# Down stage of a fused decoder layer: reordered stores and loads, eight sums moved to the mixer, norm turns among the last copies

## The diff under test

The last five stores of the up stage are issued in two groups, three of them behind the load of block 6 and two behind that of block 7 (before: all five behind block 6). The first four rows of x are loaded at blocks 9, 11, 13 and 15 instead of 7, 8, 10 and 11; r21 at blocks 15 to 25 instead of 9 and 14 to 23. Eight of the conditioning sums (those at q = 29, 31, 32, 56, 58, 60, 62 and 64) leave the down stage, with four of its five tile loads; the mixer does 40 sums instead of 32, at more places in heads 1 to 3. For unit 0's norm, turns start at q = 74 instead of 69, no low is done before the last block, and the remaining turns and lows stand between the copies of the last product. `w_high` of the first value weights moves ahead of four of the highs.

```diff
-UP_TILES, MID_TILES = 48, 2 * KT
+UP_TILES, MID_TILES = 48, 20
-DOWN_ADA_AT = [*range(4, 10), 25, 27, 29, 31, 32, 56, 58, 60, 62, 64]
+DOWN_ADA_AT = [*range(4, 10), 25, 27]
-    return ups, {21: [51], 23: [52], 26: [53], 32: [54], 36: [55]}
+    return ups, {21: [51]}
-X_LOADS = {7: 0, 8: 1, 10: 2, 11: 3, 24: 4, 27: 5, 30: 6, 33: 7}
-R21_LOADS = {9: 0, **{13 + j: j for j in range(1, FB)}}
+X_LOADS = {9: 0, 11: 1, 13: 2, 15: 3, 24: 4, 27: 5, 30: 6, 33: 7}
+R21_LOADS = {15 + j: j for j in range(FB)}
+LAST_G_STORES = {6: ("B22", "T1", "T3"), 7: ("T2", "T4")}
...
-    MID_KEYS += [("k", _h, n, 0) for n in range(1, NU)] if _h >= 2 else [("k", 1, 2, 0)] if _h else []
-    MID_KEYS += [("wq", _h), ("wu", _h)] if _h else []
+    MID_KEYS += [("k", _h, n, 0) for n in range(NU)] if _h else []
+    MID_KEYS += [("wq", _h), ("wu", _h), ("vm", _h, 7)] if _h else []
...
                     g_load(q)
-                    if q == DS:
-                        for o in ("B22", "T1", "T3", "T2", "T4"):
-                            g_store(NF - 1, o)
+                    for o in LAST_G_STORES.get(q, ()):
+                        g_store(NF - 1, o)
...
-                    if q >= 71:
-                        high(act, 0, q - 71)
+                    if q >= 74:
+                        high(act, 0, q - 74)
                     if q == 74:
                         w_high(act, "wk", 0)
-                for k in range(6, KT):
-                    high(act, 0, k)
+                high(act, 0, 3)
                 w_high(act, "wv", 0)
                 for e in range(4, KT):
+                    high(act, 0, e)
                     act.wait_ge(*x_evac(8 * 6 + 4 + e - 4 + 1))
                     square(e, 1)
...
-                        if h == 2 and n == 2:
+                        if h == 2 and n == 1:
                             act.wait_ge(*cond_in(64))
...
                     for pos in range(8):
+                        if n == 6 and pos:
+                            low(dve, 0, pos)
+                            if pos + 3 < KT:
+                                turn(dve, 0, pos + 3)
...
-                    if q >= 72:
-                        low(dve, 0, q - 72)
-                    if q >= 69:
-                        turn(dve, 0, q - 69)
+                    if q >= 74:
+                        turn(dve, 0, q - 74)
                 w_low(dve, "wk", 0)
-                for k in range(5, KT):
-                    low(dve, 0, k)
+                low(dve, 0, 0)
+                turn(dve, 0, 3)
                 evacuate(6)
...
-                        for n in range(1, NU):
+                        for n in range(NU):
                             mid_turn("k", h, n, 0)
                         conv_k(h)
                         conv_q(h)
                         mid_turn("wq", h)
                         mid_turn("wu", h)
+                        mid_turn("vm", h, 7)
```

## The program it belongs to

```python
ada = (silu(c) @ w_ada + b_ada).reshape(B, 9, D)        # shifts, scales, gates; D = 1024
h = modulate(rmsnorm(x, g_ffn1), sh1, sc1)
a, b = split(h @ w_ffn1_in);  x = x + 0.5 * gt1 * ((silu(a) * b) @ w_ffn1_out)   # D_FF = 2816
h = modulate(rmsnorm(x, g_mix), sh2, sc2)
x = x + gt2 * token_mixer(h)                            # z = h @ w_in, 4 heads, conv, state, w_out
h = modulate(rmsnorm(x, g_ffn2), sh3, sc3)
x = x + 0.5 * gt3 * swiglu(h, w_ffn2_in, w_ffn2_out)
y = modulate(rmsnorm(x, g_final), shf, scf)             # shf, scf = silu(c) @ w_ada_final
```

## Where the time went without the edit

| | before |
|---|---|
| median of 3 runs | 1304.8 us (1300.4 to 1305.45) |
| profiled execution | 1301.11 us; span of the slowest core 1299.3 us, of all cores 1291.9 to 1299.3 us |
| mean granted TensorE clock of a core | 0.975 to 0.983 |
| busy share of the span | PE 94%, DVE 68%, ACT 32%, POOL 3% |
| chain that ended last | PE 79%, DVE 8%, DMA 8%, ACT 2%, issue 2% |
| a conditioning sum in the mixer (L913) | 1309 ns mean, 32 of them |
| TensorE's waits, 520 to 810 us | 12.2 us for the low part of a block (5 times, longest 7.2), 3.0 us for unit 3 of the norm |

### One profiled run, no edit

One profiled execution on the slowest core, in us unless ns is written; L12 is line 12 of the kernel. 1 busy time (PEld: TensorE's weight loads), 2 busy tenths in 40 slices (PEclk: granted clock), 3 DMA queues, 4 the chain that ended last, 5 costly groups with the idle time before them and its releaser, 6 DMA issues.

```text
span 1299.3 us, 23628 instructions; the slowest of 8 cores (1291.9 to 1299.3 us)
## 1 busy us (share of the span) xinstructions
PE 1219.8 (94%) x9797; PEld 1183.2 (91%) x9797; DVE 880.0 (68%) x1586; ACT 421.5 (32%) x723; POOL 42.6 (3%) x43
## 2 busy tenths in 40 slices
PE   2788999999999999899999899999999999999997
PEld 1587999999999999899999798988989989889997
DVE  4695899999999998668988888744454455250003
ACT  4642222232232323343444534442241331320001
POOL 0000000000000000000011121030000000000000
PEclk9789999999999999999999999999999999999999
DMA  8707376765676656998764633746445646799910
GB/s 269 237 33 202 112 167 162 181 156 165 154 174 166 167 159 170 255 286 224 195 158 115 169 92 109 214 124 164 131 156 153 187 164 154 232 341 295 330 59 18
DMA packets 67147, 227.39 MB, mean 175 GB/s; under 512 B 8408, under 2 KB 9560, under 8 KB 54368
## 3 DMA queue, kind: packets, MB, share of 16 engines
q1 hardware_dynamic: 67040, 225.88, 61.7%
HBM read 202.76 MB, written 23.09 MB: 174 GB/s over the span
## 4 chain that ended last, share of the span: by engine, by line
PE 79%; DVE 8%; DMA 8%; ACT 2%; issue 2%; SPq 1%; DVEq 0%; ACTq 0%
PE ps L2275 19%; PE ps L2276 19%; PE ps L2277 19%; PE ps L2292 13%; PE ps L2587 3%; DMA dw_raw<-in_down_stream 2%; DMA ada_raw<-in_ada_stream 2%; PE ps L2481 2%; DMA g_ops<-g_t 2%; DMA r<-in_down_stream 1%; DMA mid_raw<-in_ada_tiles 1%; PE ps L2471 1%; DVE dw_lo L1766 1%; ACT x L1228 0%; DVE op_lo L878 0%
## 5 line engine op out<-in xcount | busy, mean ns | idle before, releaser
L2275 PE MATMUL ps<-x_hi_T,op_hi 128*128 128x258 f32 x704 | 199.7, 284 | 6.5 <-DVE u L1721 3.5
L2276 PE MATMUL ps<-x_lo_T,op_hi 128*128 128x258 f32 x704 | 199.7, 284 | 0.0
L2277 PE MATMUL ps<-x_hi_T,op_lo 128*128 128x258 f32 x704 | 198.2, 282 | 0.0
L2275 PE MATMUL ps<-dg_hi,dw_hi 128*128 128x258 f32 x616 | 177.1, 287 | 14.0 <-DVE dg_lo L1768 12.2
L2276 PE MATMUL ps<-dg_lo,dw_hi 128*128 128x258 f32 x616 | 175.8, 285 | 0.0
L2277 PE MATMUL ps<-dg_hi,dw_lo 128*128 128x258 f32 x616 | 175.7, 285 | 0.0
L2275 PE MATMUL ps<-x_hi_B,op_hi 128*128 128x258 f32 x528 | 152.2, 288 | 9.7 <-DVE hid L1730 5.6
L2276 PE MATMUL ps<-x_lo_B,op_hi 128*128 128x258 f32 x528 | 151.4, 287 | 0.0
L2277 PE MATMUL ps<-x_hi_B,op_lo 128*128 128x258 f32 x528 | 151.2, 286 | 0.0
L2275 PEld LDWEIGHTS ps<-x_hi_T,op_hi 128*128 128x128 f32 x704 | 133.2, 189 | 7.5 <-DVE u L1721 4.1
L2277 PEld LDWEIGHTS ps<-x_hi_T,op_lo 128*128 128x128 f32 x704 | 133.0, 189 | 0.0
(11 more groups left out here) (291 smaller groups left out, 2567.4 us busy)
## 6 DMA issues: line engine op xcount, KB each, us to landing
w_one<-in_w_stream SPq DMA_DIRECT2D x61, 1024.0 KB, 12.2
tile_raw<-in_ada_tiles SPq DMA_DIRECT2D x56, 512.0 KB, 4.5
up_raw<-in_up_stream SPq DMA_DIRECT2D x22, 1024.0 KB, 7.7
dg_raw<-g_ops SPq DMA_DIRECT2D x77, 258.0 KB, 4.6
mid_raw<-in_ada_tiles SPq DMA_DIRECT2D x32, 512.0 KB, 3.8
dw_raw<-in_down_stream SPq DMA_DIRECT2D x44, 256.0 KB, 4.9
g_ops<-hid SPq DMA_DIRECT2D x34, 258.0 KB, 3.8
g_ops<-g_t SPq DMA_DIRECT2D x33, 258.0 KB, 7.7
```

The costliest lines, as they stand in the source:

```text
L2275: pe.matmul(out, sh, mh, start=(first and j == 0), stop=False, skip_group_check=more)
L2276: pe.matmul(out, sh, ml, start=False, stop=False, skip_group_check=more)
L2277: ins = pe.matmul(out, sl, mh, start=False, stop=(last and j == end), skip_group_check=more)
```

## Forecast, written ahead of the run

The prediction took TensorE to bound the kernel where the change acts, except in a few holes. It summed -3.5 - 4 + 1 + 2 as about -5 to -6 us, so 1299 us, range 1290 to 1306.

## Timing with the edit

The edit cost 2.0% of the run time.

The kernel became slower: 1331.87 us against 1305.45 us (medians of five executions), ratio 1.0204 with a 95% interval of 1.0171 to 1.0237. Its profiled execution took 1329.02 us, span 1327.3 us. In part of the executions, of the kernel before too, some cores lose 25 us of span or more, and the traces that caught it show these cores at a granted clock of 0.81 in the second FFN or, once, in the mixer, so the experiments are compared by the times of single stages and their totals say little.

The account below looks back on a forecast made before the run.

Parts of the forecast that it names:

- The eight sums cost 2 us in the mixer: In the mixer, eight added tile loads and sums of 1.3 us each, mostly hidden, were charged 2 us.
- The sums that leave the down stage: In the down stage, the eight departing sums stand mostly where TensorE does not wait, so they give nothing.
- The first hole: At 541 us, the first product's last block waits for the last hidden-row stores; later loads give 3 to 4 us back.
- Fewer turns and lows in the last blocks: In the second hole, 732 to 752 us, seven turns and lows leave before the last split, giving about 4 us.
- The last low may hold the first key product: Turns and lows return between the last eight copies; the last low may delay the first key product about 1 us.
- The way to the other side: In the mixer, the in-order DMA queue waits for sums, delaying three heads 3 us each: 9 us against 7 gained, 1307 us.

## Looking back

### Why the prediction was wrong

The forecast was 1299 us, range 1290 to 1306, with 0.10 for slower by over 0.5%; the kernel took 1331.87 us against 1305.45, ratio 1.0204 (1.0171 to 1.0237). Its four terms, -3.5, -4, +1 and +2, add up to -4.5 us and not to the -5 to -6 that it wrote, which would have made it about 1300 us; that slip is small beside the misses below.

The main cause is the eight conditioning sums that moved to the mixer, above all the one that each of heads 1 to 3 got ahead of VectorE's copies of the transposed keys. Every sum needs a 512 KB tile in the one buffer, loaded only when the sum before has freed it, so a sum there costs VectorE 3.85 us of waiting and 1.28 us of work. TensorE, which had found VectorE 5.97 us early at that place in head 2, now stood for it: 14.7 us in three heads on the slowest core. Behind the pause in head 2 it ran a window of 4 us at a granted clock of 0.50 and the next at 0.65, before it was back at full clock. The mixer grew from 394.4 to 417.7 us. Moving the sums alone, with nothing else changed, gave 415.7 us. Keeping all of the change and giving the tiles a second buffer gave 393.4. Keeping one buffer and moving only that one sum per head behind the copies gave 398.5. The other loss is the seam, the stretch from the last matmul of the down stage to the first unit mean of the mixer: 9.6 us, made by the norm's turns and lows among the last copies.

Step by step:

- **The eight sums cost 2 us in the mixer, as most of their loads and work is hidden.** This step failed: 23.3 us instead of 2. I priced the sums by VectorE's mean wait of 3.4 us and counted its idle time as slack, without looking at what it had to do right behind each new sum and when TensorE needed that. The row that would have told is VectorE's wait of 5.97 us for the transposes in head 2: that is its slack there. With the one sum put behind the copies VectorE was only 0.86 us early, so the other added sums had used up 5.1 us of it, and that last load and sum of another 5.1 us made it late. A kernel with only these three added sums, or only the other five, was not run.
- **The sums that leave the down stage give nothing there.** As far as can be told this held. With only the sums moved the down stage took 240.5 us, with only the norm turns moved 241.0, against 243.5 in the one profiled execution of the kernel before, and 2.2 of those 3.0 us are there by block 11, ahead of any sum that left.
- **The first hole, where TensorE waits for the last stores, gives 3 to 4 us back.** The size was right. With the stores and loads changed alone the down stage took 236.2 us against 243.5, but part of that lies in the one profiled execution of the kernel before: of the eight kernels traced, the four with the old order reach block 11 of the stage after 37.4 us in the mean and the four with the new one after 33.5, 3.9 us less. That the loads of x were what held the store is argued from the trace; stores, x and r21 were only moved together.
- **Fewer turns and lows in the last blocks give about 4 us back.** This failed: nothing came back. On the median core the hole ahead of block 73, from the last matmul ahead of it to its first, is 8.2 to 8.4 us in every kernel with the new turns and 6.8 to 7.4 us in every one with the old. By the timeline, not by an experiment, the reason is the order of the work: VectorE did less, but ScalarE's high stood ahead of its split of the next block, and the turn it needed now came just in time: ScalarE waited for VectorE 2.86 us and VectorE for ScalarE 2.90 us.
- **The last low may hold the first key product for about 1 us.** Mis-sized: the seam between the last product and the unit mean grew from 2.7 to 12.3 us. On core 7 TensorE waited 7.6 us of that for the last low, and then ran the key product at 0.21 us a matmul instead of 0.12, which is 24 x 0.09 = 2.2 us. I added up VectorE's instructions (0.4 us each) and left out the round trip: copy, ScalarE's square and high, low, then the next copy, 2.82 us a row. With the highs put ahead of the squares 3.9 us came back. The rest is, by the timeline, VectorE's own catching up after GpSimd's split of the value weights, during which one turn took 4.80 us; before the change that split held a low in the same way, but the copies alone stood behind it, and they ran off before TensorE had ended.
- **The way to the other side: 1307 us, as the queue waits for each mixer sum before the next tile load and so delays weights and head starts by 3 us a head.** The direction was right and the chain of load and sum too, but the traces show no wait of TensorE for late weights in the mixer. The loss sat in VectorE's order, and at 23.3 us it was over twice the 9 us given.

### What to carry to other kernels

Idle time of an engine is no price for new work: look at the instruction that comes next on it, who waits for that, and how early it is now (here 5.97 us). Work that needs a transfer into a single buffer costs its latency in program order; give it a second buffer or put it behind what another engine waits for. When a producer and a consumer on two in-order engines are moved together to the last moment, each turn becomes a round trip, and it has to be costed with everything that stands in front of it on both engines.

### What the runs showed of the hardware

- A VectorE instruction of 0.48 us took 4.80 us while GpSimd split weights for 4.60 us, starting 0.08 us after it, and one of 0.49 us took 4.72 us beside a split of 4.77 us in another kernel. In the Trainium skill, the page "SBUF — State Buffer", section "Who interferes with whom", says that a VectorE instruction with two inputs in SBUF contends with a GpSimd instruction that reads SBUF, and calls the ports that they share an exclusive lock; both of these read SBUF, and the trace agrees, as VectorE's instruction ended 0.28 us after GpSimd's.
- A second tile buffer in the mixer, with each load issued one sum earlier, took the mixer from 417.7 to 393.4 us. The Trainium skill's page "Trainium Kernel Development and Optimization", section "Best Practices", asks to double-buffer so that transfer and compute overlap; these runs agree, and also show that reordering one instruction per head got 19.2 of those 24.3 us without the memory.
- A pause of about 5 us in the key transposes, before which TensorE had been busy, was followed by a window at a granted clock of 0.50, which is 1.2 GHz of 2.4: 22 matmuls in 4 us where the same stretch before had 36. The price of that hole is thus more than its idle time.
